# Pooling mixer by token tile, second output unit's weights in two idle buffers, and an earlier release of the opening unit's bank

**Profiler page.** The page is one execution under the profiler, slowest core; times in us unless marked ns, Lnnn a source line. Parts: engine busy times, 40 slices in busy tenths (PEclk is TensorE's granted clock), DMA queues, the critical chain, the costliest instruction groups (busy, mean ns, idle before and its releaser), DMA issues.

```text
span 1390.6 us, 16279 instructions
## 1 busy us (share of the span) xinstructions
PE 1339.8 (96%) x6233; PEld 1096.6 (79%) x6233; DVE 823.0 (59%) x1118; ACT 659.6 (47%) x1054; POOL 81.4 (6%) x114
## 2 busy tenths in 40 slices
PE   2999999999999999999999999999999999999997
PEld 2788877788888788888787888887888888888885
DVE  5686767867565654457447554556544575755454
ACT  2665555454454543445655444444444444544342
POOL 3400100100000100001001000000000010100000
PEclk9999999999999999999999999999999999999998
DMA  9766654558455655545534654647555555565551
GB/s 338 248 227 227 215 209 154 180 181 301 153 190 174 212 182 204 189 182 185 179 121 152 218 196 161 202 164 227 190 201 181 182 195 196 184 202 191 168 203 55
DMA packets 156717, 268.38 MB, mean 193 GB/s; under 512 B 9477, under 2 KB 101717, under 8 KB 155616
## 3 DMA queue, kind: packets, MB, share of 16 engines
q1 hardware_dynamic: 148896, 239.43, 49.9%
q0 software_dynamic: 7744, 27.91, 6.0%
HBM read 266.21 MB, written 1.07 MB: 192 GB/s over the span
## 4 chain that ended last, share of the span: by engine, by line
PE 85%; DVE 6%; DMA 4%; ACT 2%; POOL 1%; issue 1%; SPq 0%; DVEq 0%; ACTq 0%; POOLq 0%
PE UP L672 16%; PE UP L674 16%; PE UP L673 16%; PE Y L672 9%; PE Y L674 9%; PE Y L673 9%; PE TB L746 3%; DVE WL L1415 2%; DMA RAW<-in_w_in 1%; DMA RAW<-in_ffn_w_gu 1%; DMA X<-in_x 1%; POOL RS L599 1%; POOL VAR L598 1%; PE Y L776 1%; ACT WH L1064 1%
## 5 line engine op out<-in xcount | busy, mean ns | idle before, releaser
L1415 DVE TENSOR_TENSOR WL<-RAW,WH 128x1024 fp32r<-128x1024 f32 (+2 forms) x446 | 511.8, 1194 | 181.9 <-ACT WH L1064 176.5
L1064 ACT CAST WH<-RAW 128x1024 fp32r<-128x1024 f32 (+2 forms) x446 | 433.5, 1031 | 214.7 <-PE Y L674 120.2
L672 PE MATMUL UP<-WH,AH 128*128 128x512 f32 (+1 forms) x1136 | 458.6, 404 | 5.5 <-DVE WL L1415 3.3
L674 PE MATMUL UP<-WH,AL 128*128 128x512 f32 (+1 forms) x1136 | 443.8, 391 | 0.0
L673 PE MATMUL UP<-WL,AH 128*128 128x512 f32 (+1 forms) x1136 | 442.7, 390 | 0.0
L672 PEld LDWEIGHTS UP<-WH,AH 128*128 128x128 f32 x1136 | 214.2, 189 | 52.5 <-issue 9.7
L674 PEld LDWEIGHTS UP<-WH,AL 128*128 128x128 f32 x1136 | 213.9, 188 | 45.2
L673 PEld LDWEIGHTS UP<-WL,AH 128*128 128x128 f32 x1136 | 214.6, 189 | 40.2 <-issue 0.5
L672 PE MATMUL Y<-WH,HH 128*128 128x512 f32 (+1 forms) x496 | 193.6, 390 | 0.0
L674 PE MATMUL Y<-WH,HL 128*128 128x512 f32 (+1 forms) x496 | 191.6, 386 | 0.0
L673 PE MATMUL Y<-WL,HH 128*128 128x512 f32 (+1 forms) x496 | 191.5, 386 | 0.0
(11 more groups left out here) (215 smaller groups left out, 916.9 us busy)
## 6 DMA issues: line engine op xcount, KB each, us to landing
RAW<-in_ffn_w_gu SPq DMA_DIRECT2D x176, 512.0 KB, 4.8
RAW<-in_ffn_w_down SPq DMA_DIRECT2D x80, 512.0 KB, 4.2
RAW<-in_w_mlp SPq DMA_DIRECT2D x64, 512.0 KB, 4.2
RAW<-in_w_in SPq DMA_DIRECT2D x38, 512.0 KB, 5.3
PIECE<-in_w_ada POOLq DMA_DIRECT2D x32, 512.0 KB, 5.6
RAW<-in_a_w_in SPq DMA_DIRECT2D x24, 512.0 KB, 4.7
WADA<-in_w_ada SPq DMA_DIRECT2D x7, 1024.0 KB, 10.0
RAW<-in_w_out SPq DMA_DIRECT2D x8, 512.0 KB, 4.2
```

The lines of the kernel that those rows point to most:

```text
L672: pe.matmul(dst, ah, wh, start=first, stop=False)
L674: return pe.matmul(dst, al, wh, start=False, stop=last)
L1064: act.copy(WH[:, u % 2, q * n:(q + 1) * n], raw_half(u, q // 2)[:, (q % 2) * n:(q % 2 + 1) * n]).then_inc(wh_done, 1)
L1415: ve.tensor_tensor(WL[:, u % 2, o], raw_half(u, q // 2)[:, (q % 2) * n:(q % 2 + 1) * n], WH[:, u % 2, o].bitcast(F32), ALU.subtract).then_ ...
```

**Starting point.**

| | before |
|---|---|
| time, median of 3 runs | 1390.99 us (1390.16 to 1391.39) |
| the profiled execution's own time | 1392.31 us |
| its span | 1390.6 us |
| TensorE matmul (PE) busy | 1339.8 us, 96% |
| VectorE (DVE) busy | 823.0 us, 59% |
| ScalarE (ACT) busy | 659.6 us, 47% |
| chain that ended last | PE 85%, DVE 6%, DMA 4%, ACT 2%, POOL 1%, issue 1% |
| granted TensorE clock, mean | 0.997 of full |

**Reference program.**

```python
def second_block(x, ...):
    for i in range(DEPTH_2):                      # DEPTH_2 = 2
        x = layer_norm(DEEPNORM_ALPHA * x + 0.5 * swiglu(x, ffn_w_gu[i, 0], ffn_w_down[i, 0]), ...)
        if kind == 0:
            y = moba_attention(x, a_w_in[j], a_w_out[j], rel_bias)
        elif kind == 1:
            y = pool_mixer(x, b_w_in[j], b_w_group[j], b_scale[j], b_w_out[j])
...
        x = layer_norm(DEEPNORM_ALPHA * x + y, ln_g[i, 1], ln_b[i, 1])
        x = layer_norm(DEEPNORM_ALPHA * x + 0.5 * swiglu(x, ffn_w_gu[i, 1], ffn_w_down[i, 1]), ...)
    return x

def pool_mixer(h, w_in, w_group, scale, w_out):
    """Four channel groups: trailing causal mean over 2/4/8/16 positions minus the token, per-group linear, per-channel scale."""
    u = h @ w_in
    counts = jnp.arange(1, S + 1, dtype=jnp.float32)
    pooled = []
    for g, w in enumerate(POOL_WINDOWS):
        ug = u[..., g * POOL_GROUP:(g + 1) * POOL_GROUP].astype(jnp.float32)
        cs = jnp.cumsum(ug, axis=1)
        cs_lag = jnp.pad(cs, ((0, 0), (w, 0), (0, 0)))[:, :S]
        mean = (cs - cs_lag) / jnp.minimum(counts, float(w))[:, None]
        pooled.append(mean - ug)
    p = jnp.stack(pooled, axis=2).astype(h.dtype)
    y = jnp.einsum('bsgc,gcd->bsgd', p, w_group).reshape(B, S, D_MODEL) * scale
    return y @ w_out
```

**Modification.** It does three things. (1) The pooling matmuls go by token tile and half of the channels, with turns `("pool", t, h)`: tile 0 uses only its own 128x128 block of POOLM, and tile 1 its own block and the first 16 columns that reach back into tile 0. They are placed among the last `bin` block and the grouped matmuls, and ScalarE's and VectorE's work of the stage is put in another order. (2) The raw weights of the second output unit are loaded into TAB (RAW1) and PIECE, with semaphores of their own, and the following unit's loads wait for the unit before it. (3) The bank of the opening unit is free once VectorE has read the logits (`lf_in`), not when their log-sigmoid is done (`lf_done`).

```diff
--- before.py
+++ after.py
@@ -184,7 +184,7 @@
     chain("c3")
     ffn(1)
     ffn(2)
-    keys.extend(("pool", j) for j in range(4))
+    keys.extend(("pool", t, h) for t in range(TOK) for h in range(2))
     chain("g")
     chain("c4")
     ffn(3)
@@ -328,6 +328,7 @@
 
         raw_in = [sem("raw_in0"), sem("raw_in1")]
         raw1_in = sem("raw1_in")
+        bout_in = [sem("bout_in0"), sem("bout_in1")]
         wh_done = sem("wh_done")
         wl_done = sem("wl_done")
         mm_done = sem("mm_done")
@@ -406,7 +407,7 @@
             name = UNITS[u][0]
             k = name[0]
             if k == "misc":
-                up_emptied.append((lf_done, tok + 1))
+                up_emptied.append((lf_in, tok + 1))
             elif k in ("vd", "vf", "gate") or (k == "moba" and name[1] >= 4):
                 copies += 1
                 up_emptied.append((up_copied, copies))
@@ -432,15 +433,22 @@
             n = min(4, -(-(q + 1) * width * kts // (width_was * kts_was)))
             return (mm_done, MM_NO[u - 2, 1]) if n == 4 else (w_taken, 3 * (u - 2) + n)
 
+        last_bout = UNIT[("bout", 1)]
+
         def raw_half(u, half):
 
+            if u == last_bout:
+                return (RAW1, PIECE[:, :, :].rearrange("p a b -> p (a b)"))[half]
             return RAW1 if (u, half) == (1, 0) else RAW[:, half, :]
 
         def raw_landed(u, half):
 
             if (u, half) == (1, 0):
                 return raw1_in, 32
-            return raw_in[half], 32 * (u if half == 0 and u > 1 else u + 1)
+            if u == last_bout:
+                return bout_in[half], 32
+            n = u + 1 - (u > last_bout)
+            return raw_in[half], 32 * (n - 1 if half == 0 and u > 1 else n)
 
         def emptied(b):
 
@@ -499,8 +507,11 @@
 
             for u, (name, kind, width, kts) in enumerate(UNITS):
                 for half in range(2):
-                    if u and (u, half) != (1, 0):
-                        sp.wait_ge(wl_done, 2 if (u, half) == (2, 0) else 4 * u - 2 + 2 * half)
+                    if u == last_bout:
+                        sp.wait_ge(*((y_done, 2 * NF + MH), (piece_used, 32))[half])
+                    elif u and (u, half) != (1, 0):
+                        last = 2 if (u, half) == (2, 0) else 4 * u - 2 + 2 * half
+                        sp.wait_ge(wl_done, last - 4 if u == last_bout + 1 else last)
                     n = width * kts // 2
                     dst = raw_half(u, half)[:, 0:n]
                     if name[0] == "misc":
@@ -1004,26 +1015,27 @@
             ffn(1, "c3", (("f", 1), 0, X))
             ffn(2, ("f", 1), (("f", 2), 0, X))
 
-            for tok in range(TOK):
-                for g in range(2):
-                    ready((("f", 2), tok, g))
-                    deep(UNIT[("bin", g)], tok, AH, AL, 4 * g, g == 0, g == 1, "bin",
-                         (("f", 2), 1, X) if (tok, g) == (0, 1) else None)
-            pe.wait_ge(uu_done, 2)
-            pe.wait_ge(in_pool, 32)
-            for j in range(4):
-                dst = bank_of(("pool", j))
-                for i in range(2):
-                    cb = 2 * j + i
-                    for s in range(2):
-                        mm = pe.matmul(dst[:, 256 * i:256 * i + 256], UU[:, s, cb * P:(cb + 1) * P],
-                                       POOLM[:, cb // 2, s, :], start=(s == 0), stop=(s == 1))
+            def pooled(tok, half):
+
+                dst = bank_of(("pool", tok, half))
+                pe.wait_ge(uu_done, tok + 1)
+                for i in range(4):
+                    cb = 4 * half + i
+                    ch = slice(cb * P, (cb + 1) * P)
+                    mm = pe.matmul(dst[:, i * P:(i + 1) * P], UU[:, tok, ch], POOLM[:, cb // 2, tok, tok * P:(tok + 1) * P],
+                                   start=True, stop=tok == 0)
+                    if tok:
+                        n = max(WINDOWS)
+                        mm = pe.matmul(dst[:, i * P:i * P + n], UU[:, 0, ch], POOLM[:, cb // 2, 0, P:P + n],
+                                       start=False, stop=True)
                 mm.then_inc(tr_done, 1)
-            u = UNIT[("grp",)]
-            for tok in range(TOK):
+
+            def grouped(tok, half):
+
+                u = UNIT[("grp",)]
                 ts = slice(tok * P, (tok + 1) * P)
-                for g in range(4):
-                    ready(("pool", g))
+                ready(("pool", tok, half))
+                for g in (2 * half, 2 * half + 1):
                     for k in range(2):
                         o = g * 512 + k * 256
                         quarters(u, tok, o + 256)
@@ -1031,8 +1043,27 @@
                         mm = three(Y[tok][g // 2][:, (g % 2) * 256:(g % 2 + 1) * 256], HH[:, 2 * g + k, ts],
                                    HL[:, 2 * g + k, ts], WH[:, u % 2, w], WL[:, u % 2, w], k == 0, k == 1)
                         quarter_taken(mm, u, tok, o + 256)
-                mm.then_inc(mm_done, 1)
-            chain_turns("g", 0, Z)
+                if half:
+                    mm.then_inc(mm_done, 1)
+
+            for tok in range(TOK):
+                for g in range(2):
+                    if (tok, g) == (1, 1):
+                        pe.wait_ge(in_pool, 32)
+                        pooled(0, 0)
+                        pooled(0, 1)
+                    ready((("f", 2), tok, g))
+                    deep(UNIT[("bin", g)], tok, AH, AL, 4 * g, g == 0, g == 1, "bin",
+                         (("f", 2), 1, X) if (tok, g) == (0, 1) else None)
+            grouped(0, 0)
+            pooled(1, 0)
+            grouped(0, 1)
+            pooled(1, 1)
+            pe.wait_ge(uu_done, 2)
+            grouped(1, 0)
+            turn(("g", 0, 0), 4, Z[:, 0, 0:HALF])
+            grouped(1, 1)
+            turn(("g", 0, 1), 4, Z[:, 0, HALF:D])
             for tok in range(TOK):
                 for g in range(2):
                     ready(("g", tok, g))
@@ -1376,15 +1407,26 @@
             ffn(2, ("f", 1))
             norm_high(("f", 2), UNIT[("dn", 2, 5)] + 1, False)
             chain_high(("f", 2), 1)
-            for tok in range(TOK):
+            def pool_high(tok, half):
+
+                high(("pool", tok, half), HH[:, 4 * half:4 * half + 4, tok * P:(tok + 1) * P], HALF)
+
+            def pool_input(tok):
+
                 act.wait_ge(mm_done, MM_NO[UNIT[("bin", 1)], tok])
                 act.copy(UU[:, tok, 0:HALF], Y[tok][0][:, :])
                 act.copy(UU[:, tok, HALF:D], Y[tok][1][:, :]).then_inc(uu_done, 1)
-                if tok == 0:
-                    round_unit(UNIT[("grp",)])
-            for j in range(4):
-                round_unit(UNIT[("bout", 0)], (j,))
-                high(("pool", j), HH[:, 2 * j:2 * j + 2, :], HALF)
+
+            pool_input(0)
+            round_unit(UNIT[("grp",)])
+            pool_high(0, 0)
+            pool_high(0, 1)
+            pool_input(1)
+            round_unit(UNIT[("bout", 0)], (0,))
+            pool_high(1, 0)
+            round_unit(UNIT[("bout", 0)], (1,))
+            pool_high(1, 1)
+            round_unit(UNIT[("bout", 0)], (2, 3))
             chain_high("g", 0)
             round_unit(UNIT[("bout", 1)])
             chain_high("g", 1)
@@ -1838,17 +1880,30 @@
             layer_norm(("f", 2), ("dn", 2, 5), "f2", 0.5 / ALPHA, 3)
             chain_low(("f", 2), 1)
             split_unit(UNIT[("grp",)])
-            for j in range(4):
-                low(("pool", j), HL[:, 2 * j:2 * j + 2, :], HH[:, 2 * j:2 * j + 2, :], HALF)
-                split_unit(UNIT[("bout", 0)], (j,))
-            for tok in range(TOK):
+            def pool_low(tok, half):
+
+                at = (slice(None), slice(4 * half, 4 * half + 4), slice(tok * P, (tok + 1) * P))
+                low(("pool", tok, half), HL[at], HH[at], HALF)
+
+            def pool_scaled(tok):
+
                 ve.wait_ge(mm_done, MM_NO[UNIT[("grp",)], tok])
                 for h in range(2):
                     s = slice(h * HALF, (h + 1) * HALF)
-                    ins = ve.tensor_tensor(Z[:, tok, s], Y[tok][h][:, :], ADA[:, 0, s], ALU.mult)
-                    ins.then_inc(tmp_v, 1)
-                if tok == 0:
-                    chain_low("g", 0)
+                    ve.tensor_tensor(Z[:, tok, s], Y[tok][h][:, :], ADA[:, 0, s], ALU.mult).then_inc(tmp_v, 1)
+
+            pool_low(0, 0)
+            pool_low(0, 1)
+            split_unit(UNIT[("bout", 0)], (0,))
+            pool_low(1, 0)
+            pool_scaled(0)
+            pool_low(1, 1)
+            split_unit(UNIT[("bout", 0)], (1,))
+            chain_low("g", 0, (0,))
+            split_unit(UNIT[("bout", 0)], (2,))
+            chain_low("g", 0, (1,))
+            split_unit(UNIT[("bout", 0)], (3,))
+            pool_scaled(1)
             split_unit(UNIT[("bout", 1)])
             chain_low("g", 1)
             layer_norm("c4", ("bout", 1), "bout", 1 / ALPHA, 4)
```

**Predicted.** TensorE, busy 96% of the span, was taken to bound the kernel. Savings of 2.7 us (passes), 1.15 us (first gap) and 0.7 us (last wait) were summed to 4.5 us, giving 1386.5 us, range 1385.2 to 1388.5.

**Outcome.** About level: a run takes 0.18% less time than it did.

| | before | after |
|---|---|---|
| time, median of 20 runs | 1391.34 us (1390.16 to 1392.89) | 1389.03 us (1386.54 to 1390.45) |
| ratio to before, 95% interval | | 0.9982 (0.9975 to 0.9988) |
| the profiled execution's own time | 1392.31 us | 1387.91 us |
| its span | 1390.6 us | 1386.2 us |
| TensorE matmul busy | 1339.8 us | 1339.2 us |

The change made the kernel 2.3 us faster (0.17%), about half of the 4.5 us that were forecast; the time lies above the range. The two profiled executions are 4.4 us apart, more than the medians, because before's was a long one among its runs and after's a short one.

The account below looks back on a forecast made before the run.

Parts of the forecast that it names:

- the opening: First block's projection: TensorE's 1.42 us logits wait disappears, the next wait grows from 0.89 us by the same amount; counted zero.
- three terms: Pooling stage, between input and output projection: 2.7 us from cheaper passes, 1.15 us from the first gap, 0.7 us of waiting.
- The passes: Pooling matmuls: 32 passes of 256 columns become 32 of 128 and 16 of 16; 7.17 us to 4.5, 2.7 saved.
- The gap of 1.15 us: After the last input-projection matmul, while ScalarE copies the projection out: closes, because first-tile pooling moves earlier; 1.15 us saved.
- The last wait: End of the pooling stage, about 1.0 us waiting for the transposed half: 0.7 us of it saved.
- The early load of the second output unit: Second output unit's weights: loading them early only removes a later risk; counted zero.
- The way that the prediction feared: Output projection starves over 4.5 us because VectorE splits the first output unit late; about 1391.5 us; chance of slower 0.03.

**Why the prediction missed.**

The main cause: pooling by token tile, with the second output unit's weights loaded early, gained 3.9 us in the trace, and the early release of the opening unit's bank took about 1.5 us of it back. The release joined two waits of TensorE into one of 2.1 us, behind which the granted clock was halved for 3.4 us. 3.9 less 1.5 us is 2.4 us; the changed kernel measured 1389.03 us against 1391.34 before, 2.3 us less.

The step that failed is the opening (the first block's projection, where the forget logits are made), which the prediction put at zero. It saw rightly that TensorE's wait of 1.42 us for the logits would vanish and the next one, of 0.89 us for a ScalarE copy behind a DMA, would grow by as much: it grew to 2.11 us. It counted idle time alone, and took it as the same whether it lies in two pieces or in one. In the trace of the changed kernel the clock falls to 0.50 from 62.7 to 66.1 us, the index products take 1.07 us instead of 0.61 for four, and the work behind them starts 1.5 us late.

Traces and timings together show that it is the clock and that it counts. The early release alone made the kernel before 0.9 us slower (1.0009, 1.0000 to 1.0018). With the release undone the changed kernel's ratio to before went from 0.9982 to 0.9968. And with the release kept and the wait partly filled by ten idle transposes the clock stayed full in both traces, and the kernel took 1387.82 us, where the changed kernel took 1389.29 us on the same chip. The intervals of single kernels reach 0.9 to 1.5 us to either side. Over all runs, 31 of the changed kernel and 20 with the release undone or the wait filled, the difference is 1.5 us, with a 95% interval of about 0.9 to 2.2. Part of the lag can be given back later: some 30 us on, TensorE waits behind a weight load in both kernels (0.69 us before, 0.21 after), and there the lag shrinks from 1.5 to 1.0 us.

The pooling stage was forecast by three terms that sum to 4.5 us and gave 3.9 us, so 0.6 us of the 2.2 us that were missing lie here:

- The passes were to save 2.7 us and saved 1.9: 7.17 us became 1.78 us for the first tile and 1.76 and 1.69 us for the halves of the second, 5.23 us. These are 48 passes of 0.109 us. A 16-column pass takes as long as a 128-column pass, 0.11 us from one weight load to the next, the top of the range that the prediction gave it, where it had taken the middle. The Trainium skill, in "TensorE: Matmul & The Clock Gate", section "LDWEIGHTS (loading the stationary operand)", puts a load of the stationary operand at P / 1.2 ns for P columns; for the 128 columns here that makes an estimate of 107 ns. The trace agrees, with weight loads 0.11 us apart.
- The gap of 1.15 us while ScalarE copied the projection out closed entirely, as forecast: TensorE went from the projection into the first tile's grouped matmuls without a wait.
- The last wait, of 1.0 us, was to shrink by 0.7 us and vanished. This offsets part of what the passes lacked.

The three make 4.1 us; the grouped matmuls and the transposes, now in pieces, took 0.2 us more than before. The traces of all five measurements that have both the new order and the early load agree: 46.7 to 46.8 us from the transposes ahead of the input projection to those ahead of the next feed-forward stage, where both traces with the old order have 50.7 us. Timed, the 20 runs with the release undone or the wait filled were 4.1 us under the kernel before, in the mean.

The early load of the second output unit was put at zero, as the removal of a later risk. With the new order the risk is real: with that load going to the old buffer as before, and the opening's release undone, the kernel took 1390.98 us, a gain of 1.4 us, 3.1 us less than with the early load (2.6 us less by the traces). TensorE starved for 1.96 us in the second output unit, behind ScalarE's wait of 3.07 us for a half that could be loaded only when VectorE had split the first unit. So about two thirds of the stage's gain hang on the early load. The total needed no term for it, because the sum took the later stretch as unchanged, but the gain wasn't the pooling's own.

The way that the prediction feared, that VectorE would split the first output unit too late, did not come: with the early load the output projection started without a wait, and TensorE shows none until the next feed-forward stage.

**What to carry to other kernels.**

Idle time of TensorE can have a price that depends on how it lies: before taking away one wait ahead of another, ask whether the second only grows, for then nothing is gained and the clock may be lost. Here a few idle transposes in the wait, or leaving the first wait in place, kept it. A reordering that lets an engine reach the next unit earlier is worth only what that unit's load allows, so the load may have to be moved with it. And a matmul of few columns may save less than its columns promise: here 16 columns took 0.11 us a pass, as 128 did, each with a new load of weights.

**What the hardware showed beyond that.**

The granted clock fell by the opening's wait in each of the three traces that have it in one piece: after waits of 2.11 and 2.63 us in the changed kernel, and at the end of one of 2.37 us in the kernel before with the release alone. It fell in none of those where the wait lay in two pieces or was partly filled (1.42 and 0.89 us, for one; or 1.25 and 1.43 us behind some 1.25 us of transposes). Once it fell after a wait of 1.70 us, in the middle of the run, and not after waits of 1.11 us at the same place. Each fall lasted 3.4 us. The length of the wait alone does not decide: TensorE's wait of 1.96 us in the second output unit, in the kernel without the early load, left the clock full, though it is longer than 1.70 us. What decides was not settled. All this is of the time behind the first 30 us: ahead of that the rows show a full clock behind waits of up to 10.68 us, yet eight transposes there took 1.97 us and later 1.03 us, so those rows say little.
